# Reordering the stages ahead of tile 8 in an attention and pooling block: x loads, k and v halves, pool scale, u of tile 7

### What is the reference?

```python
def reference(x, c, norm_g, w_ada, b_ada, w_in, q_norm_g, k_norm_g, rel_bias,
              w_pool, pool_scale, w_out):          # x (4, 8192, 1024), DEPTH 1
    mod = c @ w_ada[l] + b_ada[l]
    shift, scale, gate = jnp.split(mod, 3, axis=-1)
    h = rms_norm(x, norm_g[l]) * (1.0 + scale[:, None, :]) + shift[:, None, :]
    proj = h @ w_in[l]                             # q, k, v, u: 512 each, z: 1024
    q = rms_norm(q per head of 64); k = rms_norm(k per head of 64)
    a_out = chunk_attention(q, k, v, rel_bias[l])  # chunks of 64, own + 8 to the left
    p_out = multiscale_pool(u, w_pool[l], pool_scale[l])   # windows 2, 4, 8, 16
    y = jnp.concatenate([a_out, p_out], axis=-1) * jax.nn.silu(z)
    x = x + gate[:, None, :] * (y @ w_out[l])
```

### What was edited?

- `copy_hT(0)` on ScalarE goes ahead of `stats(3)` (the sum of squares of tile 3); `copy_hT(2)` and `copy_hT(3)` go ahead of `square_k(0)` and `square_k(1)`.
- Keys of tiles 0 and 1 and values of tiles 0 and 1 are computed in halves: the first four products of both tiles, then the last four of both, with the transposes of tiles 2 and 3 in between.
- `pool_scale`, broadcast on the host, lies beside `w_pool` in one array of 128 x 1024: one load in place of two.
- x of tiles 6 and 7 is loaded after the first half of q's weights has landed; the gate's columns wait for the second half of z's first block in place of its first.
- In the stage of tile 7, its u is projected after the scores of tile 6, in another bank, and copied later; the two sums of the gate use one bank, one before and one after the stage's last steps. In the stage of tile 5 the squares of tile 7 go ahead of the copy of u.
- VectorE scales tile 2 ahead of three waits.

```diff
@@ -36,7 +36,7 @@
 BYT, BQT, BKT, BHT = 0, 1, 3, 2
 FIRST = {"v": 2, "u": 0, "out0": 2, "out1": 0, "z0": 1, "z1": 3, "conv": 2}
 STEADY = TDMA + 3
-GATE_BANK = (0, 3)
+GATE_BANK = (3, 3)
 PAIRS = {"u": 3, "out0": 2, "out1": 3, "z0": 2, "z1": 3, "conv": 1}
 LATER = {"v": 0, "u": 2, "out0": 1, "out1": 0, "z0": 3, "z1": 2, "conv": 0}
 
@@ -103,8 +103,7 @@
     w_uT = din("w_uT", [512, D])
     w_out = din("w_out", [D, D])
     biasT_d = din("biasT", [128, 3 * 1024])
-    wpl_d = din("wpl", [128, 512])
-    pscale = din("pscale", [1, 512])
+    wpl_d = din("wpl", [128, 1024])
     bands_d = din("bands", [128, 4 * 512], BF16)
     ident_d = din("ident", [128, 128], BF16)
     out = nc.dram_tensor("out", [TOWN, D], F32, kind="ExternalOutput").ap()
@@ -249,6 +248,8 @@
             return at("out1" if j == NHALO + 1 else "conv", j)
 
         def u_bank(j):
+            if j == TDMA:
+                return at("v", j)
             return at("v" if j == NHALO - 1 else "u", j)
 
         def h_bank(j):
@@ -365,20 +366,19 @@
             load_x(4)
             sp.wait_ge(S["v_in0"], 16)
             sp.wait_ge(S["chunk_mm"], 9)
-            sp.dma_start(out=wst, in_=wpl_d).then_inc(S["wpl_in"], 16)
-            sp.dma_start(out=ps_bc, in_=pscale.partition_broadcast(128)).then_inc(S["wpl_in"], 16)
+            sp.dma_start(out=stage[4], in_=wpl_d).then_inc(S["wpl_in"], 16)
             for g in range(4):
                 staged(16 + g, w_uT[g * 128:(g + 1) * 128, :])
             load_x(5)
+            sp.wait_ge(S["q_in0"], 16)
             load_x(6)
             load_x(7)
-            sp.wait_ge(S["q_in0"], 16)
             sp.wait_ge(S["modsum"], 4)
             sp.wait_ge(S["x_sq"], 4)
             sp.dma_start(out=biasT[:].rearrange("p a b -> p (a b)"), in_=biasT_d).then_inc(S["bias_in"], 16)
             sp.dma_start(out=bands[:], in_=bands_d).then_inc(S["band_in"], 16)
             sp.wait_ge(S["ng_set"], 1)
-            sp.wait_ge(S["z_in0"], 16)
+            sp.wait_ge(S["z_in1"], 16)
             for m in range(8):
                 load_gate(m)
                 if m == 3:
@@ -725,6 +725,25 @@
 
             pe.wait_ge(S["ident_in"], 16)
 
+            def key_half(j, half):
+                b = k_bank(j)
+                if half == 0:
+                    pe.wait_ge(S["hT_set"], j + 1)
+                    take(b)
+                for kc in range(4 * half, 4 * half + 4):
+                    weights(j, 1, kc)
+                    m = pe.matmul(bank[b][:, :], lhsT=hT_of(j)[:, kc, :], rhs=Wb[:, 1, kc, :], start=(kc == 0), stop=(kc == 7))
+                if half == 1:
+                    m.then_inc(S["k_mm"], 1)
+                    held[b] = ("kn_set", j + 1)
+
+            def halo_value_half(j, half):
+                for kc in range(4 * half, 4 * half + 4):
+                    weights(j, 2, kc)
+                    m = pe.matmul(O[:, j % 2, :], lhsT=hT_of(j)[:, kc, :], rhs=Wb[:, 2, kc, :], start=(kc == 0), stop=(kc == 7))
+                if half == 1:
+                    m.then_inc(S["v_mm"], 1)
+
             def key(j):
                 pe.wait_ge(S["hT_set"], j + 1)
                 proj(j, 1, k_bank(j), "k_mm", "kn_set", j + 1)
@@ -739,16 +758,20 @@
 
             turn_h(0, h_bank(0))
             turn_h(1, h_bank(1))
-            key(0)
-            key(1)
+            key_half(0, 0)
+            key_half(1, 0)
             turn_h(2, h_bank(2))
+            key_half(0, 1)
+            key_half(1, 1)
             turn_h(3, h_bank(3))
             key(2)
             key(3)
+            halo_value_half(0, 0)
             turn_k(0)
-            halo_value(0)
+            halo_value_half(1, 0)
             turn_k(1)
-            halo_value(1)
+            halo_value_half(0, 1)
+            halo_value_half(1, 1)
             turn_k(2)
             halo_value(2)
             turn_h(4, h_bank(4))
@@ -833,7 +856,6 @@
             pv(b, 0)
             turn_y(c)
             proj(a, 2, at("v", a), "v_mm", "v_set", no(a))
-            proj(a, 3, at("u", a), "u_mm", "u_set", nu(a))
             scores(b, 2)
             pv(b, 1)
             proj(a, 4, z_bank(a, 0), "z0_mm", "z0_set", no(a))
@@ -841,12 +863,13 @@
             proj_zT(a, z_bank(a, 1))
             scores(b, 4)
             pv(b, 2)
+            proj(a, 3, u_bank(a), "u_mm", "u_set", nu(a))
+            pv(b, 3)
             pe.wait_ge(S["gate_added"], 8)
             summed(GATE_BANK[0], gate_row[:, 0:512], "gatesum", "gate_set", 1)
-            summed(GATE_BANK[1], gate_row[:, 512:1024], "gatesum", "gate_set", 2)
-            pv(b, 3)
             conv(a)
             pv(b, 4)
+            summed(GATE_BANK[1], gate_row[:, 512:1024], "gatesum", "gate_set", 2)
 
             for s in range(OUT1, STEADY):
                 a, b, c, nxt = stages(s)
@@ -1049,16 +1072,16 @@
             stats(0)
             stats(1)
             stats(2)
+            copy_hT(0)
             stats(3)
-            copy_hT(0)
             act.wait_ge(S["cols_in"], 16)
             act.wait_ge(S["vones_set"], 1)
             act.wait_ge(S["eps_set"], 2)
             copy_hT(1)
+            copy_hT(2)
             square_k(0)
-            copy_hT(2)
+            copy_hT(3)
             square_k(1)
-            copy_hT(3)
             square_k(2)
             stats(4)
             square_k(3)
@@ -1098,8 +1121,11 @@
                     copy_yT(c)
                 expo(b, 1)
                 copy_v(a)
-                copy_u(a)
-                if s + 2 < NT:
+                if s == NHALO + 1:
+                    stats(s + 2)
+                if s != TDMA:
+                    copy_u(a)
+                if s > NHALO + 1:
                     stats(s + 2)
                 if s == NHALO + 1:
                     copy_qT(a)
@@ -1319,10 +1346,10 @@
                 h.then_inc(S["h_set"], 1)
             for i in range(2):
                 dve.tensor_copy(out=shift_row[:, i * 512:(i + 1) * 512], in_=bank[2 + i][:, :]).then_inc(S["shift_set"], 1)
+            scale_h(2)
             dve.wait_ge(S["shift_set"], 2)
             dve.wait_ge(S["vones_set"], 1)
             dve.wait_ge(S["eps_set"], 2)
-            scale_h(2)
             shift_h(2)
             scale_h(3)
             shift_h(3)
@@ -1338,7 +1365,7 @@
             norm_k(3)
             for j in range(NHALO):
                 dve.tensor_copy(out=Vaug[:, j, :, 64:65], in_=hv[:, 0:1].unsqueeze(1).to_broadcast([128, 8, 1])).then_inc(S["vone_set"], 1)
-            dve.wait_ge(S["wpl_in"], 16 * 2)
+            dve.wait_ge(S["wpl_in"], 16)
             dve.tensor_tensor(out=wps, in0=wst, in1=ps_bc, op=ALU.mult).then_inc(S["wps_set"], 1)
             sum_k(NHALO)
             norm_k(NHALO)
@@ -1628,7 +1655,8 @@
     AcT, ApT = _band_mats(False)
     Ac0T, Ap0T = _band_mats(True)
     biasT = _bias_layout(f(rel_bias)[0])
-    wpl = np.ascontiguousarray(f(w_pool)[0].transpose(1, 0, 2).reshape(128, 512))
+    wpl = f(w_pool)[0].transpose(1, 0, 2).reshape(128, 512)
+    wpl = np.ascontiguousarray(np.concatenate([wpl, np.broadcast_to(f(pool_scale).reshape(1, 512), (128, 512))], axis=1))
     bcol = np.broadcast_to(f(rel_bias)[0][:, 0], (128, 8))
     gq2 = np.ascontiguousarray(np.tile(f(q_norm_g)[0], 2).reshape(128, 1))
     gk2 = np.ascontiguousarray(np.tile(f(k_norm_g)[0], 2).reshape(128, 1))
@@ -1637,7 +1665,7 @@
         "w_ada": f(w_ada)[0], "b_ada": f(b_ada).reshape(1, 3 * D), "norm_g": f(norm_g).reshape(1, D),
         "w_in": np.ascontiguousarray(np.delete(f(w_in)[0].reshape(8, 128, 6, 512), 3, axis=2).transpose(1, 2, 0, 3).reshape(128, 5, 4096)), "w_out": f(w_out)[0], "biasT": biasT, "wpl": wpl,
         "w_uT": np.ascontiguousarray(f(w_in)[0][:, 1536:2048].T),
-        "pscale": f(pool_scale).reshape(1, 512), "ident": ident,
+        "ident": ident,
     }
     in_maps = []
     for r in range(NCORES):
```

### What did one profiled run look like?

How to read it: one execution, slowest core, us unless ns; L and a number is a source line. 1 busy time by engine, 2 the same in 40 slices (tenths; PEclk the granted TensorE clock), 3 DMA queues, 4 the chain that set the end, 5 groups by cost and what they waited for, 6 DMA issues and landing times.

```text
span 643.8 us, 17654 instructions; the slowest of 8 cores (637.1 to 643.8 us)
## 1 busy us (share of the span) xinstructions
PE 612.8 (95%) x5940; PEld 347.3 (54%) x5940; DVE 499.9 (78%) x687; ACT 361.7 (56%) x658; POOL 226.7 (35%) x261
## 2 busy tenths in 40 slices
PE   5769799999999999999999999999999999999996
PEld 2224555655455555555555555555555555555553
DVE  2665247986878888888888888888888888888786
ACT  0226457765556555566666656655566555565572
POOL 3124434454333333333333333333333333333210
PEclk9989899999999999999999999999999999999999
DMA  8999999493645545545465446454444444433323
GB/s 246 334 200 231 224 242 308 76 233 90 171 107 141 133 136 135 138 136 137 128 141 140 119 130 140 142 140 129 118 123 127 136 136 132 107 100 107 92 93 130
DMA packets 98927, 97.02 MB, mean 151 GB/s; under 512 B 79508, under 2 KB 79508, under 8 KB 98712
## 3 DMA queue, kind: packets, MB, share of 16 engines
q1 hardware_dynamic: 92136, 73.35, 43.1%
q0 software_dynamic: 6704, 22.55, 13.0%
HBM read 67.69 MB, written 16.78 MB: 131 GB/s over the span
## 4 chain that ended last, share of the span: by engine, by line
PE 81%; DMA 10%; DVE 3%; issue 3%; POOL 1%; SPq 1%; ACT 1%; DVEq 0%; ACTq 0%; POOLq 0%
PE bank L500 34%; PE bank L654 16%; PE bank L516 8%; PE Sc L507 6%; PE O L627 6%; DMA sb_Wb<-w_in 4%; DMA sb_shared<-w_ada 4%; PE Sc L599 3%; PE bank L599 2%; DMA sb_shared<-w_uT 2%; PE bank L553 1%; DVE sb_shared L1227 1%; PE O L599 1%; POOL sb_rq L1489 1%; PE O L695 1%
## 5 line engine op out<-in xcount | busy, mean ns | idle before, releaser
L500 PE MATMUL bank<-sb_Wb,sb_hT 128*128 128x512 bf16 x1096 | 259.9, 382 | 8.5 <-DMA sb_Wb<-w_in 5.6
L500 PEld LDWEIGHTS bank<-sb_Wb,sb_hT 128*128 128x128 bf16 x1096 | 101.0, 98 | 120.7 <-issue 13.3
L1028 ACT ACTIVATE sb_shared<-sb_shared 128x1024 bf16<-128x1024 f32 x96 | 102.5, 1069 | 58.8 <-DVE sb_shared L1227 58.4
L654 PE MATMUL bank<-sb_Wob,sb_late 128*128 128x512 bf16 x496 | 113.1, 379 | 0.9 <-DVE sb_qkn L1199 0.4
L1489 POOL TENSOR_TENSOR sb_rq<-sb_ssq,sb_mhalf 128x8 f32<-128x8 f32 x32 | 75.7, 2365 | 57.6 <-DVE sb_ssq L1176 57.6
L1505 POOL DMA_DIRECT2D out<-sb_xr x29 | 18.0, 620 | 175.4 <-DVE sb_xr L1269 175.4
L654 PEld LDWEIGHTS bank<-sb_Wob,sb_late 128*128 128x128 bf16 x496 | 45.8, 98 | 54.3 <-issue 1.6
L1262 DVE TENSOR_TENSOR sb_go<-bank,sb_gate 128x512 f32<-128x512 f32 x64 | 44.2, 690 | 32.3 <-PE bank L654 31.2
L1227 DVE TENSOR_TENSOR sb_shared<-bank,sb_biasT 128x1024 f32<-128x1024 f32 x53 | 64.4, 1216 | 0.6 <-PE bank L599 0.6
L1495 POOL TENSOR_TENSOR sb_rq<-sb_ssq,sb_mhalf 128x8 f32<-128x8 f32 x36 | 59.8, 1660 | 11.2 <-DVE sb_ssq L1182 10.3
L516 PEld LDWEIGHTS bank<-sb_hT,sb_Wb 128*128 128x128 bf16 x1024 | 59.5, 98 | 6.6
(11 more groups left out here) (109 smaller groups left out, 779.9 us busy)
## 6 DMA issues: line engine op xcount, KB each, us to landing
sb_xt<-xo SPq DMA_DIRECT2D x32, 512.0 KB, 4.0
sb_xr<-xo SPq DMA_DIRECT2D x32, 512.0 KB, 4.5
out<-sb_xr POOLq DMA_DIRECT2D x29, 512.0 KB, 3.0
sb_shared<-w_ada SPq DMA_DIRECT2D x17, 512.0 KB, 10.4
sb_Wb<-w_in POOLq DMA_DIRECT2D x10, 512.0 KB, 13.4
sb_xt<-xh SPq DMA_DIRECT2D x4, 512.0 KB, 14.9
sb_shared<-w_uT SPq DMA_DIRECT2D x4, 512.0 KB, 12.9
sb_Wob<-w_ada SPq DMA_DIRECT2D x4, 512.0 KB, 15.9
```

The costliest lines, as they stand in the source:

```text
L500: m = pe.matmul(bank[b][:, :], lhsT=hT_of(j)[:, kc, :], rhs=Wb[:, n, kc, :], start=(kc == 0), stop=(kc == 7))
L654: m = pe.matmul(bank[b][:, :], lhsT=yT[j % NYT][:, kc * 128:(kc + 1) * 128], rhs=Wob[:, kc, n * 512:(n + 1) * 512], start=(kc == 0), stop= ...
L1028: act.activation(out=p_of(j, u), in_=sbb[(biased(j, u) - 1) % 2], func=AF.Exp).then_inc(S["p_set"], 1)
```

### How long did it take before?

| quantity | value |
|---|---|
| median of 3 runs | 645.09 us (643.77 to 645.53) |
| profiled execution | 645.31 us |
| its span on the slowest core (core 6) | 643.8 us; cores 637.1 to 643.8 us |
| busy | TensorE 95%, VectorE 78%, ScalarE 56%, GpSimd 35% |
| transfer engines, first ten of 40 slices | tenths 8 9 9 9 9 9 9 4 9 3 |
| moved in the fifth slice (64.4 to 80.5 us) | 224 GB/s |
| a tile of x | 512.0 KB |
| chain that ended last | TensorE 81%, DMA 10%, VectorE 3%, issue 3% |

### What was expected?

TensorE lacks weights at the front, then is nearly continuous (busy 95%). Gains of 2.0 us at q and 1.6 us later make 3.6 us, less 0.8 us for VectorE: 2.8 us, giving 642.3 us, range 639.0 to 645.6 us.

### Did it help?

The kernel needs nearly the same time, 0.39% more.

The changed kernel is slower: 647.25 us (median of 6 runs) against 644.95 us for the kernel before beside it, ratio 1.0039 with a 95% interval of 1.0023 to 1.0054.

What follows compares the result with a forecast made beforehand.

Steps and rivals of the forecast that it cites:

- Tile 6's x will now land around 76 us ... so little is lost, but the margin is thin: Before w_pool's seventh fold: ScalarE's square and cast end near 78 us; that fold had begun near 80 us.
- the strongest one against it: Tile 6's x lands past 80 us, ScalarE holds casts and q's squares 2 us and more; later gate columns hold VectorE; 646.5 us.
- later gate columns that hold VectorE: Gate columns start behind z's second half; expected still in time, but holding VectorE in the 646.5 us case.
- The gain in q's second half: Front of the kernel: x of tiles 6 and 7 leaves q's transfers, saving about 2 of 3.4 us of waits for q.
- The halves of k and v: With tile 0's earlier hT they fill TensorE's first gap of 2.12 us, but alone gain nothing, since loads set the pace.
- The later stages: Waits for qT (up to 1.1 us), and most of 0.5 and 0.3 us, go: 1.6 us if most of it goes.
- the two waits that the move takes away: Later waits of 0.5 and 0.3 us, mostly removed by u behind the scores and the split gate sums.
- VectorE's return of 0.8 us: Stages 8 and 9: VectorE, busy 78% and close behind TensorE, gives back about 0.8 us of the 3.6 us gained.

### Why was the prediction wrong?

The prediction was 642.3 us with a range of 639.0 to 645.6 us, faster by 0.4%; it came out slower by 0.39%, at 647.25 us.

**What decided it.** x of tiles 6 and 7 was moved behind the landing of q's first half of the weights. On four cores of the profiled run tile 6's x was then issued between 0.4 us before and 0.7 us after GpSimd issued z's weights, shared the transfer engines with them and took up to 10.52 us to land. ScalarE squares tile 6 ahead of a cast of the pool weights, so TensorE stood still for up to 7.01 us before the seventh of its eight folds (the products that put the pool weights into u's columns), and then had a granted clock of 0.50 for the last two, which took 3.75 us in place of 2.02 us. The time is that of the slowest core: the start of its first scores, those of tile 4, moved from 87.22 to 90.00 us, and what follows them took 556.6 us before and 556.7 us after. Shown from both sides: with those two loads put back ahead, the changed kernel took 639.71 and 641.28 us, where as changed it had taken 646.72 to 648.24 us beside a kernel before of the same speed (644.71 and 644.95 us), and on another chip 0.997 (0.9957 to 0.9983) of the kernel before; with the two loads moved as the only change, the kernel before, which took 642.11 to 646.27 us, took 647.96, 649.76 and 650.61 us. With z's weights held back until tile 6's x was in, the changed kernel took 0.9973 (0.9959 to 0.9987) of the kernel before, and on its slowest core x landed in 6.12 us; 2.71 to 4.16 us of waiting for it stayed on the four cores with the latest issue. So the loss has two parts, the late issue and the shared transfer engines.

**The step that failed** is "Tile 6's x will now land around 76 us ... so little is lost, but the margin is thin". On the slowest core it landed at 79.6 us, 3.6 us later, and the seventh fold began at 81.58 us. I took the 4 to 5 us that a load takes when the queues are short, and did not ask what else is issued in that moment: z's four loads stood at 69.76 us in GpSimd's list in the trace of before, within 2 us of the expected issue of x. The prediction did name this way as the strongest one against it, ending at 646.5 us, and gave a loss of over 0.3% a chance of 0.11. That account was near in time and in its first part; its other part, later gate columns that hold VectorE, did not come. One core's trace hid the rest: the outcome is a race between two engines' lists, four cores won it (first scores at 79.0 to 79.5 us) and four lost it (82.1 to 90.0 us), and if each core loses with a chance of one in two, one of eight is almost certain to.

**The gain in q's second half** was held to be 2 us, for x out of the way. The fold that follows q's products began at 75.5 us as a mean of the eight cores before, at 73.3 us with x of tiles 6 and 7 moved alone, at 73.7 us with all of the change but that move, and at 72.8 us as changed (one profiled execution each). So the move is worth 2.2 us alone and 1.0 us on top of the rest: the size was about right. What the sum had at nothing is the other way to the same gain: joining pool_scale to w_pool. Alone it raised what the transfers moved from 50 to 60 us from 201 to 321 GB/s on the eight cores to 304 to 343 GB/s, and is worth a ratio of 0.9983 (0.9971 to 0.9995). A row for it was there to be read: the load of 256 KB for pool_scale took 8.0 us to land, the one of w_pool of the same size 5.1 us, though the former was also issued behind the latter.

On the slowest core a shorter wait gives more than itself. After its 2.77 us of waiting for q, core 6 of the kernel before had a granted clock of 0.50 from 77 to 81 us, and q's second half and the three folds behind it took 1.86 and 4.66 us; core 1, which had waited 1.83 us, kept 1.00 and took 1.02 and 3.02 us. The prediction had no term for these 2.5 us.

**The halves of k and v** gain nothing alone, the prediction said, and the runs agree as far as they go. On one chip the kernel before with only pool_scale joined to w_pool started its first scores at 78.6 to 80.6 us, and the changed kernel with x put back ahead, halves and all, at 78.5 to 80.9 us. The halves were not run alone.

**The later stages** were to give 1.6 us. Squaring tile 7 ahead of the copy of u did give 1.03 us (the stage of tile 5, 16.85 to 15.82 us, on the cores that did not wait for z's weights there). Moving u of tile 7 behind the scores and splitting the gate's sums took 1.01 us back (the stage of tile 7, 17.31 to 18.32 us). The prediction counted the two waits that the move takes away and not what u was doing where it stood: it lay between two blocks of scores, and covered the time that ScalarE and VectorE need in between. Without it TensorE waited 0.6 us for exponentials, 0.4 us for bias sums and twice 0.5 us for the copy of u, where before it had waited 1.1 us in all for the gate's copy and sum and for u. With that stage put back, the stretch from the first scores to the end was about 1 us shorter on seven of eight cores.

**VectorE's return of 0.8 us**, which rested on its busy share alone, did not come: the stage of tile 8 took 21.8 us before and 21.8 to 22.0 us after, and the whole stretch from the first scores on 556.6 us on both slowest cores, within 0.1 us. There was no net gain to give back.

The Trainium skill, "DMA: Bandwidth & Descriptors", section "Queues, rings and completion order", says that each transfer engine goes round between the queues that have work, a packet at a time; this would give two filled queues turns alike. The trace agrees, once both are at work: from 76 to 80 us on core 1 it has 115 packets of the weights' queue and 114 of the other. Over all of 69 to 80 us they are 349 and 189, because the queue with x had none in the first 3 us after its issue at 69.09 us. These packets hold about 3.7 KB each (1.30 MB in 349), and whether they are what that page calls a packet no run shows.

### What carries over to other kernels?

A load that is moved behind a semaphore is also moved among the loads of other engines: look in every issuing engine's list for what goes out at the new moment, and who waits for the moved load in program order. Look at all cores, since a race that half of them lose sets the time of the slowest. Before a projection is taken from between two dependent steps, count what it covered there, and give a load that replicates one row over all partitions a price by what the transfers move around it, not by its bytes.

### What did the runs show of the hardware that was not expected?

While a load of 256 KB that copies one row of 2 KB to 128 partitions was under way, from 50 to 55 us on core 0, the transfer engines were busy for 0.98 of the time and moved 219 GB/s; with the replicated rows read from memory in one load with w_pool they were busy for 0.95 and moved 335 GB/s.

From 69 to 80 us on core 1 the converting loads of GpSimd held 81.6% of the time of the transfer engines and x and the bias table in SyncE's queue 20.1%: 349 packets against 189, and about 0.41 us against 0.19 us for one (81.6% of 16 engines' 11 us over 349 packets, and 20.1% over 189). From 76 to 80 us, with both queues at work, the counts were 115 and 114 and the shares 70.9% and 31.4%: turns alike in number and unlike in time. With z's weights held, from 69 to 75 us on core 5, it was 0.43 us and 0.21 us (37.2% over 84 packets, and 63.8% over 294).

A standstill of TensorE of 7.01 us was followed by a granted clock of 0.50 for at least 3.8 us, and one of 2.77 us on core 6 of the kernel before by 0.50 for at least 4 us. Around 2 us it went either way: after 1.78 us of waiting core 2 of the kernel before took 1.78 us for four products, at a granted clock of 0.51 from 74.4 to 76 us, after 1.83 us core 1 took 1.02 us for four at a granted clock of 1.00.
